# Sample queries of a hybrid decoder's attention heads: products in column groups with one summing product, and state update halves as steps of their own

## The chip, the core and the metric

The kernel runs as one program on one NeuronCore of one Trainium2 chip. The metric is device time of one execution in microseconds. Before the change the median of three runs is 1480.26 us (1478.24 to 1480.42).

Five engines run their own instruction streams and wait for each other on semaphores: TensorE (PE, matrix products into PSUM, with weight loads listed apart as PEld), VectorE (DVE), ScalarE (ACT), GpSimd (POOL) and SyncE (SP, which issues most DMAs).

## The reference, cut to what matters

One decoder layer with four parallel branches reads RMSNorm(x) through one input projection; two of the branches are attention-like with matrix states, mLSTM (heads 0 to 3 in the kernel's count) and retention (heads 4 to 7). There are 1024 prompt tokens, handled in 8 chunks of 128 per head, and 8 sample sequences of 4 tokens each (32 sample rows), each with its own 128x128 state per head. For the samples of a retention head:

```
sc = einsum('blhd,bshd->bhls', q, k) * decay
intra = einsum('bhls,bshe->blhe', sc, v)
inter = einsum('blhd,bhde->blhe', q, S) * q_dec
S_new = S * c_dec + einsum('bshd,bshe->bhde', k * k_dec, v)
out = head_norm(intra + inter)
```

The mLSTM heads do the same with gates in place of the decays, carry a normaliser as a 129th state column, and divide by max(|den|, exp(-m)) before the head norm (mean and variance over the 128 channels of a row). All of it is float32.

## The kernel before, in words

**The plan.** `make_plan` writes one order of steps by hand, and every engine walks this same list (`walk`), doing those steps for which it has a handler. The backbone is large products on TensorE: a unit is one 128-column strip of the input projection, done in three blocks of 352 tokens (`blk`), each in two halves of twelve products (L1155 to L1157: three products for each of four 128-row pieces, since each f32 operand is split into a high and a low part). After each half, a "slot", the plan may put small steps: `phase` takes a table from slot number to steps. `late` moves a gate unit ("z") into third place of a phase. At the end of a unit the plan also puts a weight split (`split`, ScalarE and, one slot later, `low` on VectorE: L1936).

**The steps of a head** come from `attention(hd)`, 15 lists that a table spreads over the slots: `a` and `b` for the 8 chunks, `as` (transposes and scores of the sample rows, and on VectorE the expanded sample values `vx`, L2408), then `bs1`, `pn`, `bs2`, `pr`, an empty place and `pt` twice.

**The sample step `bs1`.** On TensorE (L1343 to L1354): the intra product into `pb[0:32]`, then eight products, one per sample sequence. `qm` holds the 32 sample queries eight times, zero outside the four columns of that sequence; each product multiplies one such 128x32 block with that sequence's state `smp[:, i]`, and all eight accumulate in the same 32 PSUM rows (L1345). Then, in the same step, the first half of the state update (`state_half`, L1353 and L1354: the sum of outer products for four sequences). ScalarE scales the inter part into `t1` (L1622), VectorE adds the intra part (L2445, signal `num_done`) and at once updates four states in place (L2438, signal `upd_done`).

**The rest.** `pn` on VectorE takes the 8 chunks and the sample rows in one go: for heads 0 to 3 the denominators (L2460 to L2464) and nine scalings (L2467), then nine statistics (L2471) and nine aggregations (L2474), signal `var_done`. `bs2` is the second state half; TensorE waits there for `upd_done` of the first, because both halves use the same PSUM columns. `pr`: ScalarE takes a root (L1626, with a table load before it), VectorE a reciprocal and a shift (L2480, L2482); each then scales its chunks (ScalarE four, L1629; VectorE five, L2487). `pt` transposes the rows back on TensorE (L1367, L1371), and VectorE multiplies them into the gate `zs` (L2498). POOL stores the updated states after `bs2` and loads the next head's.

Of the kernel before, what the change touches and what calls it, by code (L numbers as in the profile page):

```python
# [36 lines left out]
P = 128  # L37
# [36 lines left out]
def make_plan():  # L74
# [28 lines left out]
    def attention(hd):  # L103
        t = [[("a", hd, 0)]]
        t += [[("b", hd, c - 1), ("a", hd, c)] for c in range(1, CH)]
        t += [[("b", hd, CH - 1), ("as", hd)], [("bs1", hd), ("pn", hd)], [("bs2", hd)],
              [("pr", hd)], [], [("pt", hd, 0)], [("pt", hd, 1)]]
        return t
# [25 lines left out]
    for h in range(1, 4):  # L134
        if h == 1:
            phase(mlstm(1), {x: step for x, step in zip((1, 3, 5, 6, 8, 9, 11, 12, 14, 15, 16, 17, 19, 21, 22), attention(0))})
        else:
            phase(late(mlstm(h), z(h - 1)), spread(attention(h - 1), 0, 2.05))
    for h in range(4):

        steps = attention(h + 3)
        tasks = spread(steps[:6], 0, 2)
        for x, step in zip((12, 13, 14, 15, 17, 18, 19, 22, 23), steps[6:]):
# [9 lines left out]
    for x, step in zip((0, 1, 2, 4, 5, 6, 8, 9, 11, 13, 15, 16, 17, 18, 19), attention(7)):  # L153
        tasks.setdefault(x, []).extend(step)
# [390 lines left out]
def attn(hd, c):  # L545
    return hd * (CH + 1) + c


def hybrid_step(nc, xT, xtok, ngain, wa, wg, wi, wb, wo, vec, fg, gbias, c1, c2, decay, rot, ah, chist, m0, st,
                y, sa_p, sa_s, sc_p, sc_s, o_p, o_s, om_p, om_s):  # L550
    ctx = ExitStack()
    with ctx:
# [87 lines left out]
        den = sb("den", [P, CH + 1])  # L640
        shift = sb("shift", [P, CH + 1])
        att_end = spot[0]

# [165 lines left out]
        pb_ready = sem("pb_ready")  # L809
        t1_ready = sem("t1_ready")  # L810
        num_done = sem("num_done")
        qkv_act = sem("qkv_act")
# [275 lines left out]
        def _(pe):  # L1088
# [248 lines left out]
            def bs1(hd):  # L1337
                e, n = width(hd), attn(hd, CH)
                pe.wait_ge(kv_ready, n + 1)
                pe.wait_ge(sw_ready, n + 1)  # L1340
                pe.wait_ge(num_done, n)
                pe.wait_ge(smp_in, 16 * (hd + 1))
                pe.matmul(pb[0:NS, 0:e], sw[0:NS, 0:NS], v1[0:NS, 0:e], start=True, stop=True)  # L1343
                for i in range(NB):
                    pe.matmul(pb[0:NS, P + 1:P + 1 + e], qm[:, NS * i:NS * i + NS], smp[:, i, 0:e], start=(i == 0), stop=(i == NB - 1))  # L1345

                pe.wait_ge(vx_ready, hd + 1)
                state_half(hd, 0)

# [5 lines left out]

            def bs2(hd):
                pe.wait_ge(upd_done, 2 * hd + 1)
                state_half(hd, 1)

# [20 lines left out]
            def lnv(b):  # L1380
# [3 lines left out]

            walk({"blk": blk, "prod": prod, "pblk": pblk, "m0": m0, "m3": m3, "m4": m4, "m5": m5, "m6": m6, "m7": m7, "mws": mws,
                  "a": a, "b": b, "as": as_, "bs1": bs1, "bs2": bs2, "pt": pt, "lnm": lnm, "lnv": lnv})


# [34 lines left out]
        def _(act):  # L1423
# [193 lines left out]
            def bs1(hd):  # L1617
                inter, _, _ = head(hd)
                e = width(hd)
                act.wait_ge(upd_ready, 2 * hd + 1)  # L1620
                act.wait_ge(num_done, attn(hd, CH))
                act.activation(t1[0:NS, 0:e], pb[0:NS, P + 1:P + 1 + e], ACT.Copy, scale=inter(CH)[0:NS]).then_inc(t1_ready, 1)  # L1622

# [151 lines left out]
        def _(pool):  # L1775
# [39 lines left out]

            def upd(hd):

                pool.wait_ge(upd_done, 2 * hd + 2)
                pool.dma_start(o_s[hd], smp[:, :, :]).then_inc(smp_out, 16)  # L1819
                pool.wait_ge(cn_final, 2 * hd + 2)  # L1820
                pool.dma_start(o_p[hd], cn[hd % 2][:, :]).then_inc(cn_out[hd % 2], 16)
                if hd < 7:
                    pool.wait_ge(smp_out, 16 * (hd + 1))
                    pool.dma_start(smp[:, :, :], st[hd + 1]).then_inc(smp_in, 16)
# [81 lines left out]
            def m6():  # L1906
# [6 lines left out]

            walk({"blk": blk, "split": split, "m6": m6, "m7": m7, "bs2": upd, "pr": pr, "pt": pt, "spill": spill, "comb_split": comb_split, "t4": t4,
                  "osplit": osplit, "ext_out": state_out, "hist": hist, "ahist": ahist_load})
# [8 lines left out]
        def _(dve):  # L1924
# [45 lines left out]
            dve.wait_ge(ident_in, 16)  # L1970
            TT(sel[:, :], ident[0:IFW, 0:IFC], ident[0:IFW, IFW - IFC:IFW], ALU.add).then_inc(sel_ready, 1)
            dve.wait_ge(hl_dve, 9)

# [438 lines left out]
            def b(hd, c):  # L2412
                n, e = attn(hd, c), width(hd)
                dec = head(hd)[2](c)

                dve.wait_ge(t1_ready, n + 1)
                s = cn[hd % 2]
# [23 lines left out]

            def bs1(hd):
                n, e = attn(hd, CH), width(hd)
                dve.wait_ge(t1_ready, n + 1)
                own(TT(rt[0:NS, CH, 0:e], t1[0:NS, 0:e], pb[0:NS, 0:e], ALU.add))  # L2445
                own.wait()
                dve.sem_inc(num_done, 1)
                state_half(hd, 0)

            def bs2(hd):  # L2450
                state_half(hd, 1)

            def pn(hd):

                rows = [(c, P) for c in range(CH)] + [(CH, NS)]
                if hd < 4:
                    dcol = rt[:, :, P:P + 1]
                    exm = ex[:, 1, :].rearrange("p (c h) -> p c h", h=4)[:, :, hd:hd + 1]
                    d3 = den[:, :].unsqueeze(2)
# [4 lines left out]
                    own(dve.reciprocal(den[:, :], den[:, :]))  # L2464
# [10 lines left out]
                own.wait()  # L2475
                dve.sem_inc(var_done, 1)

# [108 lines left out]
            def fin_first(part):  # L2586
                for i in range(2):
# [4 lines left out]
            walk({"low": low, "fin": fin_first, "blk": blk, "prod": prod, "pblk": pblk, "comb": comb, "comb4": comb4, "tap_a": tap_a, "tap_s": tap_s, "m1": m1, "m2": m2, "m3": m3, "m4": m4, "m5": m5, "m6": m6, "m7": m7, "mw": mw, "mws": mws,  # L2592
                  "a": a, "b": b, "as": as_, "bs1": bs1, "bs2": bs2, "pn": pn, "pr": pr, "pt": pt, "tap": tap,
                  "ln0": ln0, "ln1": ln1, "ln1b": ln1b, "ln2": ln2, "ln3": ln3})
# [143 lines left out]
```

## Time and profile before

| what | us |
|---|---|
| median of three runs | 1480.26 |
| the profiled execution | 1478.4 |
| its span, first to last instruction | 1476.6 |
| TensorE busy | 1458.7 (99%) |
| VectorE busy | 914.5 (62%) |
| ScalarE busy | 520.1 (35%) |
| POOL busy | 580.5 (39%) |

TensorE's products are pipelined: the duration of one record is longer than the distance from its start to the next one's, so a stretch of TensorE's work is measured from start to start. In timeline rows, the text in square brackets at the end is the idle time of the engine before that row and what ended it.

### The profile page before, as it was taken

What the parts mean: (1) busy time and instruction counts of PE and PEld (TensorE: products, weight loads), DVE (VectorE), ACT (ScalarE), POOL (GpSimd) and SP (SyncE); (2) the same over time, 40 slices, a digit from 0 to 9 for tenths busy, and PEclk for the clock granted to TensorE, in tenths of its full rate; (3) what the DMA queues carried; (4) which work ended last, traced back from release to release, by engine and by line L of the source; (5) the groups of instructions that cost most, each with busy time, mean ns of one, the idle gap of its engine ahead of it and who ended that gap; (6) DMA issues with size and microseconds to landing.
All of it is one profiled execution on the core that took longest, in us unless ns stands there. A gap on an engine that the chain in (4) does not pass through costs nothing.

```text
span 1476.6 us, 26706 instructions
## 1 busy us (share of the span) xinstructions
PE 1458.7 (99%) x10318; PEld 1420.6 (96%) x10318; DVE 914.5 (62%) x1786; ACT 520.1 (35%) x1071; POOL 580.5 (39%) x456
## 2 busy tenths in 40 slices
PE   8999999999999999999999999999999999999998
PEld 8999999999999999999999999999999999999786
DVE  6455352556666665677977878867656324885542
ACT  6342333333334345333333342334454422220221
POOL 1000000000011021787777767776777844662100
PEclk9999999999999999999999999999999999999999
DMA  8120222212021121322223221222222476754222
GB/s 316 44 87 29 89 67 80 74 44 91 30 91 62 58 80 50 106 92 91 67 94 95 87 81 68 73 102 88 95 81 102 148 238 207 234 159 149 109 83 78
DMA packets 65527, 148.37 MB, mean 100 GB/s; under 512 B 7976, under 2 KB 36920, under 8 KB 65272
## 3 DMA queue, kind: packets, MB, share of 16 engines
q1 hardware_dynamic: 58008, 120.06, 24.3%
q0 software_dynamic: 6192, 22.27, 4.2%
q10 hardware_dynamic: 1200, 4.33, 0.7%
q8 instruction: 82, 1.34, 0.4%
q14 instruction: 45, 0.37, 0.1%
HBM read 110.99 MB, written 35.64 MB: 99 GB/s over the span
## 4 chain that ended last, share of the span: by engine, by line
PE 88%; DVE 5%; DMA 2%; POOL 2%; issue 1%; ACT 1%; SPq 0%; DVEq 0%; ACTq 0%; POOLq 0%
PE bank L1204 11%; PE bank L1206 11%; PE bank L1205 11%; PE bank L1155 9%; PE bank L1157 9%; PE bank L1156 9%; PE bank L1222 4%; PE bank L1223 4%; PE bank L1224 4%; PE bank L1416 1%; PE bank L1417 1%; PE bank L1418 1%; PE sums_ps L1312 1%; PE sums_ps L1327 1%; PE sums_ps L1331 1%
## 5 line engine op out<-in xcount | busy, mean ns | idle before, releaser
L1155 PE MATMUL bank<-h_hi,w_hi 128*128 128x352 f32 x960 | 319.4, 333 | 1.2 <-POOL w_lo L1802 1.0
L1157 PE MATMUL bank<-h_hi,w_lo 128*128 128x352 f32 x960 | 309.2, 322 | 0.0
L1156 PE MATMUL bank<-h_lo,w_hi 128*128 128x352 f32 x960 | 308.4, 321 | 0.0
L1204 PE MATMUL bank<-h_hi,t_hi 128*128 128x264 f32 x896 | 256.2, 286 | 0.0
L1205 PE MATMUL bank<-h_lo,t_hi 128*128 128x264 f32 x896 | 254.6, 284 | 0.0
L1206 PE MATMUL bank<-h_hi,t_lo 128*128 128x264 f32 x896 | 254.1, 284 | 0.0
L1802 POOL TENSOR_TENSOR t_lo<-stage,t_hi 128x512 fp32r<-128x512 f32 x144 | 194.7, 1355 | 139.5 <-ACT t_hi L1458 139.4
L1204 PE MATMUL bank<-c_hi,t_hi 128*128 128x264 f32 x672 | 191.3, 285 | 2.1 <-DVE part L2073 2.1
L1206 PE MATMUL bank<-c_hi,t_lo 128*128 128x264 f32 x672 | 191.0, 284 | 0.0
L1205 PE MATMUL bank<-c_lo,t_hi 128*128 128x264 f32 x672 | 190.3, 283 | 0.0
L1155 PEld LDWEIGHTS bank<-h_hi,w_hi 128*128 128x128 f32 x960 | 180.5, 188 | 2.9 <-POOL w_lo L1802 1.3
L1156 PEld LDWEIGHTS bank<-h_lo,w_hi 128*128 128x128 f32 x960 | 181.1, 189 | 0.0
L1157 PEld LDWEIGHTS bank<-h_hi,w_lo 128*128 128x128 f32 x960 | 180.3, 188 | 0.0
L1458 ACT ACTIVATE t_hi<-stage 128x512 fp32r<-128x512 f32 x144 | 90.9, 632 | 225.0 <-PE bank L1224 103.4
L1204 PEld LDWEIGHTS bank<-h_hi,t_hi 128*128 128x128 f32 x896 | 168.4, 188 | 0.8 <-issue 0.2
L1205 PEld LDWEIGHTS bank<-h_lo,t_hi 128*128 128x128 f32 x896 | 168.5, 188 | 0.5
L1206 PEld LDWEIGHTS bank<-h_hi,t_lo 128*128 128x128 f32 x896 | 168.5, 188 | 0.0
L2511 DVE SCALAR_TENSOR_TENSOR sums_ps<-ext,vc,sums_ps 128x1024 f32<-128x1024 f32 x116 | 149.1, 1285 | 13.3 <-ACT sums_ps L1715 9.7
L1819 POOL DMA_DIRECT2D out_o_s<-smp x8 | 4.4, 555 | 385.3 <-DVEq L2440 385.3
L1802 POOL TENSOR_TENSOR t_lo<-wsum,t_hi 128x512 fp32r<-128x512 f32 x84 | 111.0, 1323 | 81.2 <-ACT t_hi L1458 81.1
L1204 PEld LDWEIGHTS bank<-c_hi,t_hi 128*128 128x128 f32 x672 | 126.3, 188 | 2.7 <-issue 2.6
L1206 PEld LDWEIGHTS bank<-c_hi,t_lo 128*128 128x128 f32 x672 | 126.4, 188 | 0.0
(369 smaller groups left out, 2879.2 us busy)
## 6 DMA issues: line engine op xcount, KB each, us to landing
stage<-in_wa SPq DMA_DIRECT2D x64, 512.0 KB, 3.3
piece<-g_rows SPq DMA_DIRECT2D x96, 176.0 KB, 2.7
stage<-in_wg SPq DMA_DIRECT2D x32, 512.0 KB, 3.5
g_rows<-sgt SPq DMA_DIRECT2D x120, 132.0 KB, 1.9
o_raw<-o_rows SPq DMA_DIRECT2D x16, 528.0 KB, 6.2
stage<-in_wb SPq DMA_DIRECT2D x32, 256.0 KB, 2.8
xt<-in_xT SPq DMA_DIRECT2D x6, 704.0 KB, 12.7
o_rows<-zs POOLq DMA_DIRECT2D x8, 528.0 KB, 3.0
```

The lines of the kernel that those rows point to most:

```text
L1155: pe.matmul(out, hi, h_hi[:, k, tok(b)], start=(k == 0), stop=False)
L1156: pe.matmul(out, hi, h_lo[:, k, tok(b)], start=False, stop=False)
L1157: mm = pe.matmul(out, lo, h_hi[:, k, tok(b)], start=False, stop=(k == KD - 1))
L1204: pe.matmul(out, hi, a_hi(k), start=(first and k == 0), stop=False, skip_group_check=True)
L1205: pe.matmul(out, hi, a_lo(k), start=False, stop=False, skip_group_check=True)
L1206: mm = pe.matmul(out, lo, a_hi(k), start=False, stop=(k == 3), skip_group_check=True)
L1222: pe.matmul(out, hi, o_hi[n][:, k, tok(b)], start=(k == 0), stop=False)
L1223: pe.matmul(out, hi, o_lo[n][:, k, tok(b)], start=False, stop=False)
L1224: mm = pe.matmul(out, lo, o_hi[n][:, k, tok(b)], start=False, stop=(k == 3))
L1458: act.activation(dst_of(item)[0], split_src(item), ACT.Copy).then_inc(hi_done, 1)
L1802: pool.tensor_tensor(lo, split_src(item), hi.bitcast(F32), ALU.subtract).then_inc(lo_done, 1)
L2511: own(dve.scalar_tensor_tensor(cc[g][:, 0:TP] if k == CW - 1 else conv_ps, ext[g % 2][:, k:k + TP], vc[:, g, V_CW + k:V_CW + k + 1], conv_ ...
```

## The change

The eight query products go to four groups of 32 PSUM rows (`pb[32g:32g+32]`, g = i mod 4), two products accumulating in each group. ScalarE copies all 128 rows to `t1` and the intra part to `rt`. A new step `bsum` on TensorE multiplies `t1` with `sel4`, a 128x32 matrix of four stacked identities, which sums the four groups; VectorE then scales the sum and adds the intra part in one instruction, which now gives `num_done`.

The state halves leave `bs1` and become steps `st` 0 and 1. The first waits for the expanded values and for `num_done` of the sample rows; the second, as before, for the first half's `upd_done`. `pn` is cut in two: part 0 for the eight chunks stands with `bs1`, part 1 for the sample rows with `bsum`. The steps' slots move a little. `sel4` is made at the start by three additions on VectorE. POOL's store of the states hangs on the second half.

```diff
@@ attention(hd)
-        t += [[("b", hd, CH - 1), ("as", hd)], [("bs1", hd), ("pn", hd)], [("bs2", hd)],
-              [("pr", hd)], [], [("pt", hd, 0)], [("pt", hd, 1)]]
+        t += [[("b", hd, CH - 1), ("as", hd)], [("bs1", hd), ("pn", hd, 0)], [("bsum", hd), ("pn", hd, 1)],
+              [("pr", hd), ("st", hd, 0)], [("st", hd, 1)], [("pt", hd, 0)], [("pt", hd, 1)]]
@@ slots of the 15 steps: head 0, heads 3 to 6 (the last nine), head 7; heads 1 and 2 stay
-(1, 3, 5, 6, 8, 9, 11, 12, 14, 15, 16, 17, 19, 21, 22)
+(1, 3, 5, 6, 8, 9, 11, 12, 14, 15, 17, 18, 19, 21, 22)
-(12, 13, 14, 15, 17, 18, 19, 22, 23)
+(12, 13, 14, 15, 17, 18, 20, 22, 23)
-(0, 1, 2, 4, 5, 6, 8, 9, 11, 13, 15, 16, 17, 18, 19)
+(0, 1, 2, 4, 5, 6, 8, 9, 11, 13, 14, 15, 16, 18, 20)
@@ TensorE
                 for i in range(NB):
-                    pe.matmul(pb[0:NS, P + 1:P + 1 + e], qm[:, NS * i:NS * i + NS], smp[:, i, 0:e], start=(i == 0), stop=(i == NB - 1))
-
-                pe.wait_ge(vx_ready, hd + 1)
-                state_half(hd, 0)
+                    g = NS * (i % 4)
+                    mm = pe.matmul(pb[g:g + NS, P + 1:P + 1 + e], qm[:, NS * i:NS * i + NS], smp[:, i, 0:e], start=(i < 4),
+                                   stop=(i >= 4))
+                mm.then_inc(groups_done, 1)
+
+            def bsum(hd):
+                e = width(hd)
+                if hd == 0:
+                    pe.wait_ge(sel4_ready, 1)
+                pe.wait_ge(groups_ready, hd + 1)
+                pe.matmul(pb[0:NS, P + 1:P + 1 + e], sel4[:, :], t1[:, 0:e], start=True, stop=True).then_inc(sum_ready, 1)
-            def bs2(hd):
-                pe.wait_ge(upd_done, 2 * hd + 1)
-                state_half(hd, 1)
+            def st_(hd, half):
+                if half == 0:
+                    pe.wait_ge(vx_ready, hd + 1)
+                    pe.wait_ge(num_done, attn(hd, CH) + 1)
+                else:
+                    pe.wait_ge(upd_done, 2 * hd + 1)
+                state_half(hd, half)
@@ ScalarE, bs1
-                act.wait_ge(upd_ready, 2 * hd + 1)
+                act.wait_ge(groups_done, hd + 1)
                 act.wait_ge(num_done, attn(hd, CH))
-                act.activation(t1[0:NS, 0:e], pb[0:NS, P + 1:P + 1 + e], ACT.Copy, scale=inter(CH)[0:NS]).then_inc(t1_ready, 1)
+                own(act.activation(t1[:, 0:e], pb[:, P + 1:P + 1 + e], ACT.Copy))
+                own(act.activation(rt[0:NS, CH, 0:e], pb[0:NS, 0:e], ACT.Copy))
+                own.wait()
+                act.sem_inc(groups_ready, 1)
@@ POOL, state store
-            def upd(hd):
-
+            def upd(hd, half):
+                if half == 0:
+                    return
                 pool.wait_ge(upd_done, 2 * hd + 2)
@@ VectorE, at the start
+            own(TT(sel4[:, :], ident[:, 0:NS], ident[:, NS:2 * NS], ALU.add))
+            for g in range(2, 4):
+                own.wait()
+                own(TT(sel4[:, :], sel4[:, :], ident[:, g * NS:(g + 1) * NS], ALU.add))
+            own.wait()
+            dve.sem_inc(sel4_ready, 1)
@@ VectorE
-            def bs1(hd):
-                n, e = attn(hd, CH), width(hd)
-                dve.wait_ge(t1_ready, n + 1)
-                own(TT(rt[0:NS, CH, 0:e], t1[0:NS, 0:e], pb[0:NS, 0:e], ALU.add))
+            def bsum(hd):
+                e, inter, out = width(hd), head(hd)[0](CH), rt[0:NS, CH, 0:width(hd)]
+                dve.wait_ge(sum_ready, hd + 1)
+                own(dve.scalar_tensor_tensor(out, pb[0:NS, P + 1:P + 1 + e], inter[0:NS], out, ALU.mult, ALU.add))
                 own.wait()
                 dve.sem_inc(num_done, 1)
-                state_half(hd, 0)
-
-            def bs2(hd):
-                state_half(hd, 1)
-
-            def pn(hd):
-
-                rows = [(c, P) for c in range(CH)] + [(CH, NS)]
+            def pn(hd, part):
+                rows = [(CH, NS)] if part else [(c, P) for c in range(CH)]
+                cs = slice(CH, CH + 1) if part else slice(0, CH)
...
-                dve.sem_inc(var_done, 1)
+                if part:
+                    dve.sem_inc(var_done, 1)
...
-                  "a": a, "b": b, "as": as_, "bs1": bs1, "bs2": bs2, "pn": pn, "pr": pr, "pt": pt, "tap": tap,
+                  "a": a, "b": b, "as": as_, "bsum": bsum, "st": state_half, "pn": pn, "pr": pr, "pt": pt, "tap": tap,
```

The diff writes out the slot tables alone, without the lines around them, and leaves out the new semaphores' names. In `pn`, the denominators are taken for the columns `cs`.

## Rows read from the trace of the kernel before

**Rows 1.** Page: TensorE's busy time (share) and instructions; granted clock in 40 slices.

```profile
PE 1458.7 (99%) x10318; PEld 1420.6 (96%) x10318; DVE 914.5 (62%) x1786; ACT 520.1 (35%) x1071; POOL 580.5 (39%) x456
...
PEclk9999999999999999999999999999999999999999
```

**Rows 2.** Waits of TensorE: us in total, times, longest.

```profile
PE sums_ps L1371 <- DVEq L2500: 1.9, 1, 1.9
```

**Rows 3.** Timeline, head 4's sample step, TensorE: start us, us, engine, line, instruction.

```profile
399.34 0.32 PE L1157 MATMUL bank<-h_hi,w_lo 128*128 128x352 f32 x1
...
399.93 1.94 PE L1345 MATMUL sums_ps<-smp,qm 128*32 128x128 f32 x16
401.80 0.45 PE L1353 MATMUL sums_ps<-vx,k 96*128 96x390 f32 x1
...
402.37 0.32 PE L1156 MATMUL bank<-h_lo,w_hi 128*128 128x352 f32 x1
```

**Rows 4.** Timeline around head 4's second state half, TensorE.

```profile
405.88 0.32 PE L1157 MATMUL bank<-h_hi,w_lo 128*128 128x352 f32 x1
...
406.50 0.33 PE L1156 MATMUL bank<-h_lo,w_hi 128*128 128x352 f32 x1
```

**Rows 5.** Timeline around head 4's lone sample transpose, TensorE.

```profile
418.37 0.32 PE L1156 MATMUL bank<-h_lo,w_hi 128*128 128x352 f32 x1
418.53 0.32 PE L1157 MATMUL bank<-h_hi,w_lo 128*128 128x352 f32 x1
418.78 0.24 PE L1371 MATMUL sums_ps<-cst,rt 32*128 32x32 f32 x1
...
419.22 0.32 PE L1156 MATMUL bank<-h_lo,w_hi 128*128 128x352 f32 x1
```

**Rows 6.** Timeline, head 0 from the sample step to `pr`, several engines.

```profile
133.93 0.32 PE L1157 MATMUL bank<-h_hi,w_lo 128*128 128x352 f32 x1
...
136.15 0.51 DVE L2005 COPY qkv<-bank 128x352 f32<-128x352 f32 x1
...
137.93 1.12 DVE L2438 SCALAR_TENSOR_TENSOR smp<-smp,decs,sums_ps 128x129 f32<-128x129 f32 x4
...
139.16 0.45 PE L1353 MATMUL sums_ps<-vx,k 96*128 96x390 f32 x1
139.21 0.17 DVE L2460 SCALAR_TENSOR_TENSOR den<-rt 128x9 f32<-128x9 f32 x1 [0.15 <-DVE smp L2438]
...
139.88 2.44 DVE L2467 SCALAR_TENSOR_TENSOR rt<-rt,den,so 128x128 f32<-128x128 f32 x9
...
142.35 1.84 DVE L2471 BATCH_NORM_STATS2 stat<-rt 128x6 f32<-128x128 f32 x9
...
144.22 0.71 DVE L2474 BATCH_NORM_AGGREGATE mv<-stat 128x2 f32<-128x6 f32 x9
...
145.02 0.31 ACT L1626 ACTIVATE rstd<-mv,sse 128x9 f32<-128x9 f32 x1 [0.89 <-DVEq L2476]
...
147.02 0.22 DVE L2480 RECIPROCAL rstd<-rstd 128x9 f32<-128x9 f32 x1
...
147.59 1.35 DVE L2487 TENSOR_SCALAR rt<-rt,rstd,shift 128x128 f32<-128x128 f32 x5 [0.15 <-DVE shift L2482]
```

**Rows 7.** Timeline of head 3, the same stretch.

```profile
339.63 0.32 PE L1157 MATMUL bank<-h_hi,w_lo 128*128 128x352 f32 x1
...
341.86 0.51 DVE L2022 TENSOR_TENSOR zs<-bank,sg 128x352 f32<-128x352 f32 x1
...
352.75 1.22 DVE L1936 TENSOR_TENSOR w_lo<-stage,w_hi 128x1024 fp32r<-128x1024 f32 x1
```

**Rows 8.** Timeline of head 7, the same stretch.

```profile
574.25 0.32 PE L1157 MATMUL bank<-h_hi,w_lo 128*128 128x352 f32 x1
...
581.17 0.47 ACT L1508 ACTIVATE sg<-bank 128x352 f32<-128x352 f32 x1 [3.02 <-PE bank L1157]
581.65 1.28 ACT L1626 ACT_TABLE_LOAD   x1
```

More of the change, by code:

```diff
@@ L135, in make_plan @@
         if h == 1:
-            phase(mlstm(1), {x: step for x, step in zip((1, 3, 5, 6, 8, 9, 11, 12, 14, 15, 16, 17, 19, 21, 22), attention(0))})
+            phase(mlstm(1), {x: step for x, step in zip((1, 3, 5, 6, 8, 9, 11, 12, 14, 15, 17, 18, 19, 21, 22), attention(0))})
         else:
@@ L142, in make_plan @@
         tasks = spread(steps[:6], 0, 2)
-        for x, step in zip((12, 13, 14, 15, 17, 18, 19, 22, 23), steps[6:]):
+        for x, step in zip((12, 13, 14, 15, 17, 18, 20, 22, 23), steps[6:]):
             tasks.setdefault(x, []).extend(step)
@@ L152, in make_plan @@
     tasks = {}
-    for x, step in zip((0, 1, 2, 4, 5, 6, 8, 9, 11, 13, 15, 16, 17, 18, 19), attention(7)):
+    for x, step in zip((0, 1, 2, 4, 5, 6, 8, 9, 11, 13, 14, 15, 16, 18, 20), attention(7)):
         tasks.setdefault(x, []).extend(step)
@@ L641, in hybrid_step @@
         shift = sb("shift", [P, CH + 1])
+        sel4 = sb("sel4", [P, NS])
         att_end = spot[0]
@@ L810, in hybrid_step @@
         t1_ready = sem("t1_ready")
+        sel4_ready = sem("sel4_ready")
+        groups_done = sem("groups_done")
+        groups_ready = sem("groups_ready")
+        sum_ready = sem("sum_ready")
         num_done = sem("num_done")
@@ L1385, in _ @@
             walk({"blk": blk, "prod": prod, "pblk": pblk, "m0": m0, "m3": m3, "m4": m4, "m5": m5, "m6": m6, "m7": m7, "mws": mws,
-                  "a": a, "b": b, "as": as_, "bs1": bs1, "bs2": bs2, "pt": pt, "lnm": lnm, "lnv": lnv})
+                  "a": a, "b": b, "as": as_, "bs1": bs1, "bsum": bsum, "st": st_, "pt": pt, "lnm": lnm, "lnv": lnv})
             ring = bank + [tb, pb]
@@ L1617, in bs1 @@
             def bs1(hd):
-                inter, _, _ = head(hd)
                 e = width(hd)
-                act.wait_ge(upd_ready, 2 * hd + 1)
+                act.wait_ge(groups_done, hd + 1)
                 act.wait_ge(num_done, attn(hd, CH))
-                act.activation(t1[0:NS, 0:e], pb[0:NS, P + 1:P + 1 + e], ACT.Copy, scale=inter(CH)[0:NS]).then_inc(t1_ready, 1)
+                own(act.activation(t1[:, 0:e], pb[:, P + 1:P + 1 + e], ACT.Copy))
+                own(act.activation(rt[0:NS, CH, 0:e], pb[0:NS, 0:e], ACT.Copy))
+                own.wait()
+                act.sem_inc(groups_ready, 1)
             def pr(hd):
@@ L1912, in m6 @@
                                nm_row[:, :].rearrange("r t -> (r t)").partition_broadcast(P)).then_inc(nm_spread, 16)
-            walk({"blk": blk, "split": split, "m6": m6, "m7": m7, "bs2": upd, "pr": pr, "pt": pt, "spill": spill, "comb_split": comb_split, "t4": t4,
+            walk({"blk": blk, "split": split, "m6": m6, "m7": m7, "st": upd, "pr": pr, "pt": pt, "spill": spill, "comb_split": comb_split, "t4": t4,
                   "osplit": osplit, "ext_out": state_out, "hist": hist, "ahist": ahist_load})
@@ L2414, in b @@
                 dec = head(hd)[2](c)
-                dve.wait_ge(t1_ready, n + 1)
+                dve.wait_ge(t1_ready, CH * hd + c + 1)
                 s = cn[hd % 2]
@@ L2440, in state_half @@
                 dve.sem_inc(upd_done, 1)
-            def bs1(hd):
-                n, e = attn(hd, CH), width(hd)
-                dve.wait_ge(t1_ready, n + 1)
-                own(TT(rt[0:NS, CH, 0:e], t1[0:NS, 0:e], pb[0:NS, 0:e], ALU.add))
+            def bsum(hd):
+                e, inter, out = width(hd), head(hd)[0](CH), rt[0:NS, CH, 0:width(hd)]
+                dve.wait_ge(sum_ready, hd + 1)
+                own(dve.scalar_tensor_tensor(out, pb[0:NS, P + 1:P + 1 + e], inter[0:NS], out, ALU.mult, ALU.add))
                 own.wait()
                 dve.sem_inc(num_done, 1)
-                state_half(hd, 0)
-            def bs2(hd):
-                state_half(hd, 1)
-            def pn(hd):
-                rows = [(c, P) for c in range(CH)] + [(CH, NS)]
+            def pn(hd, part):
+                rows = [(CH, NS)] if part else [(c, P) for c in range(CH)]
+                cs = slice(CH, CH + 1) if part else slice(0, CH)
                 if hd < 4:
-                    dcol = rt[:, :, P:P + 1]
-                    exm = ex[:, 1, :].rearrange("p (c h) -> p c h", h=4)[:, :, hd:hd + 1]
-                    d3 = den[:, :].unsqueeze(2)
+                    dcol = rt[:, cs, P:P + 1]
+                    exm = ex[:, 1, :].rearrange("p (c h) -> p c h", h=4)[:, cs, hd:hd + 1]
+                    d3 = den[:, cs].unsqueeze(2)
                     own(dve.scalar_tensor_tensor(d3, dcol, -1.0, dcol, ALU.mult, ALU.max))
@@ L2463, in pn @@
                     own.wait()
-                    own(dve.reciprocal(den[:, :], den[:, :]))
+                    own(dve.reciprocal(den[:, cs], den[:, cs]))
                     own.wait()
```

## The prediction

> **What bounds the kernel now.** Read the page's busy table first: TensorE is busy for 1458.7 of 1476.6 us [rows 1], so the end moves by what is added to or taken from TensorE's own sequence, and by the time it stands still. Then the waits of TensorE: the longest single one that can be moved is 1.9 us, before the last head's sample transpose L1371, for a VectorE step [rows 2]. Last, the timeline around each head's sample step. The stream of large products starts one every 0.16 us (418.37 to 418.53, [rows 5]), so a "slot" of the plan, twelve of them, lasts 1.92 us. What a small step costs is the gap it makes in that stream: from the start of the last large product before it to the start of the second one after it, less two pitches.
>
> By that measure today's sample step (intra product, eight query products, first state half) costs 402.37 - 399.34 - 0.32 = 2.71 us [rows 3]; a state half by itself 406.50 - 405.88 - 0.32 = 0.30 us [rows 4]; one lone 32-row transpose 419.22 - 418.53 - 0.32 = 0.37 us [rows 5]. A head pays 2.71 + 0.30 = 3.01 us, of which the query products are 401.80 - 399.93 = 1.87 us: 16 records, 0.117 us each, because every f32 product runs as two records [rows 3].
>
> **TensorE's own work after the change.** Call S the time of the eight products in column groups. The sample step keeps 2.71 - 0.30 - 1.87 = 0.54 us beside S. Both state halves cost 0.30 us each. The new summing product is a step alone in the stream: 0.37 us as the lone transpose, plus some 0.2 us since it has two records of 0.117 and the transpose one short one; 0.57 us (bounds 0.37, if only the switching counts, and 0.81, with another gap of 0.24). Together 1.71 + S against 3.01: a head gains 1.30 - S.
>
> No row shows products in different column groups side by side, so S is bounded. Serial: 1.87 us. All four at once: 4 x 0.117 = 0.47 us. Between: the two records of one product lie next to each other and use the same group. If records start in program order, the second must wait for the first, and only the next product's first record can run beside it: 8 x 0.117 + 0.117 = 1.05 us. I take that, since [rows 3] show a steady pair per product; it gains 0.25 us a head.
>
> The Trainium skill, "TensorEngine Tiling (Array Packing)", section Theoretical Speedup, promises up to 4x for a small dimension of 32 or less; the estimate by it is the 0.47 us end. Against it stands "TensorE: Matmul & The Clock Gate", Part 3, whose products start and end in strict program order; with two records a product that makes the middle case. No run here shows either.
>
> **The waits that the new order adds.** The plan's step after the sum now reads: `pr`, then first state half. TensorE has no `pr`; VectorE has both and takes them in that order. So VectorE first waits for ScalarE's square root, scales five chunks, and only then updates the first half of the state; TensorE waits for that update before its second state half. Before, VectorE updated the first half ahead of the statistics. Also new: the first half waits for the summed rows, behind which every later large product is queued on TensorE. The chain on VectorE, head by head, with the parts' durations from [rows 6]: denominators 0.67 us (139.21 to 139.88), nine scalings 2.44, nine statistics 1.84, nine aggregations 0.71, the whole of `pr` 1.92 (147.02 to 147.59 + 1.35), a completion wait 0.15, four state updates 1.12, from their end to TensorE's start 0.11 (139.05 to 139.16), and 0.31 for the root.
>
> Head 0. VectorE is free at 136.66. Part 0 for eight chunks: 0.67 + (8/9)(2.44 + 1.84 + 0.71) + 0.15 = 5.3, to 142.0. The block copy of its slot 0.53 (0.51 there), to 142.5; the sum's multiply-add with its wait 0.43 (estimate: one of the four updates, 0.28, and 0.15), to 143.0; part 1 one short row of each operation and four waits, 1.4, to 144.4. Now the weight subtraction of the unit that has just ended stands ahead of `pr`, since `pr` has moved past the start of the next unit: 1.22 us [rows 7], to 145.6. `pr` and its wait to 147.7, four updates to 148.85, TensorE at 148.95, half done at 149.25. Before, the same slots ended at: stream end 134.09 plus 2.71 and 0.17 (an entry wait that stays), the half 0.30 and a wait before it of some 0.4 (139.16 where 134.09 + 2.88 + 1.92 = 138.89 was due, and a late weight load), four slots 7.68: 145.35. The loss is 3.9 us, whatever S is, because VectorE's chain doesn't depend on S.
>
> Head 3. VectorE free at 342.4 [rows 7]; the same chain, with a gate multiplication 0.5 in place of the copy, reaches TensorE at 354.75 and ends at 355.05. Before: 339.79 + 2.88 + 0.30 + five slots 9.6 = 352.57. Loss 2.5 us.
>
> Head 7 has one slot between all steps. TensorE ends the slot before the first half at 574.41 + 1.59 + 1.92 + 0.57 + 1.92 = 580.4; ScalarE then runs a sigmoid 0.47, the table load 1.28 that precedes each root, and the root 0.31 [rows 8], so 582.6 with hand-over. `pr` to 584.75, updates and release 586.0, half done 586.3. Before: 574.41 + 3.01 + 5.76 = 583.2. Loss 3.1 us; but its last transpose now stands two slots behind the first one's, not one, and the 1.9 us wait of [rows 2] goes: net 1.2.
>
> Heads 1 and 2 have two slots between the steps and no unit start in the way: `pr` and update end under a microsecond before TensorE asks. They gain 0.25 each. Heads 4 to 6 have no denominators: the chain is 2.8 us shorter than head 3's and ends about 0.15 us after TensorE asks, so they gain 0.1 each.
>
> Costed at nothing: ScalarE's two copies before the sum, under 0.47 each [rows 8] and 0.15 of wait, 1.1 in all inside a slot of 1.92 (uncovered, 1.1 a head); three adds of 32 columns at the start (0.17 each by the denominators' row, with waits 0 to 0.9 us, on VectorE, ahead of no product that waits for it); POOL's state store and next load, up to two slots later with the second half, where the next head wants them tens of us on. POOL's `pr` now issues its decay load before that store; what it waits for is done by then.
>
> Sum: 3.9 + 2.5 + 1.2 - 0.5 - 0.3 = +6.8 us. The profiled execution took 1478.4 us (span 1476.6), so 1485.2. The median of the three runs is 1480.26, 1.9 above it; I forecast between the frames, 1478.4 + 0.9 + 6.8 = 1486.
>
> **Rivals.** (a) Four groups at once, waits as said: heads 1 and 2 gain 0.83 each, heads 4 to 6 about 0.68 each since their chain follows TensorE's slot, head 7 loses 0.7: 3.9 + 2.5 + 0.7 - 2.0 - 1.7 = +3.4, 1482.7. For it: the products have separate weights and outputs. Against: the paired records. (b) The change doesn't do what it says, the groups run one behind the other: heads 1 and 2 lose 0.57 each, 4 to 6 about 0.7, head 7 two: 3.9 + 2.5 + 2.0 + 2.1 + 1.1 = +11.6, 1490.9. For it: the records of [rows 3] stand in line at 0.117, nothing overlaps there. (c) Faster: TensorE never waits at the second half. It decides where VectorE's chain fits under TensorE's slots: in head 0 it would have to end 3.7 us sooner, in head 3 2.5. Then eight heads gain 2.0, and 1.9 + 0.4 of today's waits go: 1478.4 + 0.9 - 4.3 = 1475 (1470 with four at once). Against: VectorE's rows leave no gap that long. (d) The long waits, 3.7 us in head 0 and 3.5 in head 7, are about twice that of [rows 2], around which the granted clock stayed at full speed, 2.4 GHz, as it did in every slice [rows 1]; if it fell to the lower level, 1.2 GHz, for a slot after each, 1.9 us more twice: 1490.
>
> **How the numbers follow.** Forecast 0.42, (a) 0.20, (b) 0.20, (c) 0.12, (d) 0.06. Range 1481.5 to 1491.5: from just under (a) to just over (b), leaving out (c) and tails. A change under 0.2% (3 us) can't be told from none. Faster: three quarters of (c), 0.09. Same: the rest of (c) and half of (a), 0.13. Slower: 0.78.
>
> **What would show it.** TensorE waiting for VectorE's updates before L1353 of the second halves in heads 0, 3 and 7, by 3.7, about 1.8 and 3 us; none in 1 and 2. VectorE's `pr` ahead of the first four updates. The query products in about 1.05 us. No wait at L1371. Wrong if the halves start unhindered, or if the wait stands at the sum instead.

## The result and the profile after

| what | before | after |
|---|---|---|
| median, us | 1480.15 (6 runs, 1478.24 to 1480.42) | 1488.38 (6 runs, 1487.09 to 1489.94) |
| ratio | | 1.0061, 95% interval 1.0050 to 1.0072 |
| profiled execution, us | 1478.4 | 1488.6 |
| its span, us | 1476.6 | 1486.8 |

The change costs 8.2 us between the medians and 10.2 us between the two profiled spans. The forecast was 1486.0 with a range of 1481.5 to 1491.5. The time lies in the range, but part of the way there was another one.

The page after, the rows that answer [rows 1], with busy time, share and instructions:

```profile
PE 1459.2 (98%) x10334; PEld 1415.5 (95%) x10334; DVE 916.2 (62%) x1801; ACT 519.6 (35%) x1079; POOL 578.8 (39%) x456
...
PEclk9999999999999999999999999999999999999999
```

TensorE is busy 0.5 us more and the span is 10.2 us longer, so on balance the loss is time in which TensorE stood still. Its busy time stays level because two things about cancel in it: shorter products, and stretches at a lower clock, both shown below. The waits of TensorE after (us in total, times, longest), against [rows 2]:

```profile
PE sums_ps L1366 <- DVEq L2467: 8.3, 6, 3.5
PE bank L1209 <- DVE part L2100: 3.8, 3, 2.9
PE sums_ps L1366 <- DVEq L2475: 3.3, 3, 1.4
```

L1366 is a state half. L2467 tells it that VectorE has updated the first half, L2475 that the summed rows are done. The 1.9 us wait of the last transpose is gone, and 11.6 us of waits before state halves have come. L1209 is a product of the convolution stage after the last head; it waits for the partial sum of VectorE (L2100). Before, the same wait (there L1204 for L2073) came to 2.1 us:

```profile
PE bank L1204 <- DVE part L2073: 2.1, 3, 1.1
```

Head 4's sample step on TensorE, against [rows 3]:

```profile
406.51 0.32 PE L1162 MATMUL bank<-h_hi,w_lo 128*128 128x352 f32 x1
406.79 0.37 PE L1348 MATMUL sums_ps<-v,sw 32*32 32x128 f32 x2
407.09 0.65 PE L1351 MATMUL sums_ps<-smp,qm 128*32 128x128 f32 x16
407.67 0.43 PE L1160 MATMUL bank<-h_hi,w_hi 128*128 128x352 f32 x1
407.94 0.32 PE L1161 MATMUL bank<-h_lo,w_hi 128*128 128x352 f32 x1
```

The same 16 records take 407.67 - 407.09 = 0.58 us from their start to the next product's, against 1.87. The step costs 407.94 - 406.51 - 0.32 = 1.11 us; it cost 2.71 with a state half in it.

Head 0, VectorE, against [rows 6] (idle time and what ended it in brackets):

```profile
141.05 0.65 DVE L2499 BATCH_NORM_AGGREGATE mv<-stat 128x2 f32<-128x6 f32 x8
141.73 0.52 DVE L2032 COPY qkv<-bank 128x352 f32<-128x352 f32 x1
142.40 0.34 DVE L2473 SCALAR_TENSOR_TENSOR rt<-sums_ps,ex,rt 32x129 f32<-32x129 f32 x1
...
144.51 1.23 DVE L1957 TENSOR_TENSOR w_lo<-stage,w_hi 128x1024 fp32r<-128x1024 f32 x1
145.66 0.21 DVE L2506 RECIPROCAL rstd<-rstd 128x9 f32<-128x9 f32 x1
...
146.22 1.36 DVE L2513 TENSOR_SCALAR rt<-rt,rstd,shift 128x128 f32<-128x128 f32 x5 [0.15 <-DVE shift L2508]
147.73 1.12 DVE L2465 SCALAR_TENSOR_TENSOR smp<-smp,decs,sums_ps 128x129 f32<-128x129 f32 x4
```

And TensorE in the same head, behind it:

```profile
145.10 0.32 PE L1162 MATMUL bank<-h_hi,w_lo 128*128 128x352 f32 x1
148.96 0.45 PE L1366 MATMUL sums_ps<-vx,k 96*128 96x390 f32 x1 [3.55 <-DVEq L2467]
...
150.69 0.50 PE L1161 MATMUL bank<-h_lo,w_hi 128*128 128x352 f32 x1
150.99 0.50 PE L1162 MATMUL bank<-h_hi,w_lo 128*128 128x352 f32 x1
```

One sees the norm (L2506 to L2513) ahead of the four updates (L2465), and TensorE standing 3.55 us until they are done. Then the large products start 0.30 us apart instead of 0.16. The windows view says why (stretch, its length, busy time of TensorE, its weight loads, VectorE, ScalarE and GpSimd, then the granted clock as a share of full speed in the third column from the end):

```profile
148.90:150.20 1.30, 1.24 (x8) 1.24 (x9) 0.69 (x3) 0.00 (x0) 0.00 (x0) 1.00 0.00 0
150.20:153.60 3.40, 3.40 (x13) 3.40 (x13) 0.44 (x2) 0.00 (x0) 1.11 (x2) 0.50 0.40 160
...
631.50:634.90 3.40, 3.40 (x18) 3.40 (x17) 2.28 (x5) 0.94 (x2) 3.26 (x4) 0.50 0.00 0
```

After the wait in head 0, and again after the wait at L1209, the granted clock is half of full speed: 1.2 GHz, for 3.4 us each. The slices of [rows 1] and of the page after all show 9, which is 90% or more: a stretch of 3.4 us doesn't show in a slice of 37. In before, the windows view gives 1.00 from 4.2 to 1471 us.

The ledger of the whole, by the measure of the prediction (gap between the large products' starts less two pitches, summed over the sample steps of all eight heads), with half of TensorE's busy time at 1.2 GHz as the clock's share. All are differences to the profile of before, in us; stretches at 1.2 GHz ahead of 100 us (serial groups, and before with the transposes later, have one) and in the last 8 us (all have one) are left out. "Median" is the difference to the median of before on the same chip.

| kernel | span | eight heads | L1209 | clock | sum | median |
|---|---|---|---|---|---|---|
| after | +10.2 | +5.4 | +1.7 | +3.4 | +10.5 | +8.2 |
| swap, all heads | +4.8 | -2.5 | +5.4 | +1.6 | +4.5 | +4.4 |
| swap, head 0 | +4.0 | +3.4 | -0.3 | 0 | +3.1 | +3.3 |
| serial groups | +16.5 | +12.9 | -0.4 | +3.4 | +15.9 | +17.2 |
| paired groups | +13.1 | +5.5 | +1.5 | +6.5 | +13.5 | +12.0 (one run) |
| after, early split | +7.6 | +5.4 | 0.0 | +1.7 | +7.1 | +6.5 |
| swap, early split | -2.9 | -2.5 | -0.2 | 0 | -2.7 | -4.0 |
| the same, later slots | -1.6 | -3.8 | +1.0 | +1.7 | -1.1 | -1.5 |
| the same, later slots in heads 0 and 3 | -5.4 | -6.1 | +0.4 | 0 | -5.7 | -7.1 |
| before, transposes later | +8.5 | -2.0 | +6.4 | +2.7 | +7.1 | +6.3 |
| before, both | -1.2 | -0.5 | -0.4 | 0 | -0.9 | -1.6 |

The three terms account for every kernel's span within 1.4 us, and within 0.9 us but for one. In that one, before with the transposes later, 1.3 us lie ahead of head 0 (its sample step begins after the product at 135.26 instead of 133.93). A span is that of one execution; before's was 1.7 us under its median.

### The profile page after: what moved, and what is told of

Read it like the earlier page. It is cut to its first block, busy times and chain, and to the rows that moved or that the text cites. A ratio compares the mean times of both kernels' runs of the same rounds, so it can differ in the third digit from the quotient of the medians.

```text
span 1486.8 us, 26784 instructions
## 1 busy us (share of the span) xinstructions
PE 1459.2 (98%) x10334; PEld 1415.5 (95%) x10334; DVE 916.2 (62%) x1801; ACT 519.6 (35%) x1079; POOL 578.8 (39%) x456
## 4 chain that ended last, share of the span: by engine, by line
PE 85%; DVE 8%; DMA 2%; ACT 2%; POOL 2%; issue 2%; SPq 0%; DVEq 0%; ACTq 0%; POOLq 0%
PE bank L1209 11%; PE bank L1211 11%; PE bank L1210 11%; PE bank L1160 9%; PE bank L1162 9%; PE bank L1161 9%; PE bank L1227 4%; PE bank L1228 4%; PE bank L1229 4%; PE bank L1433 1%; PE bank L1435 1%; PE bank L1434 1%; PE sums_ps L1317 1%; PE sums_ps L1332 1%; PE sums_ps L1336 1%
## 5 line engine op out<-in xcount | busy, mean ns | idle before, releaser
L1209 PE MATMUL bank<-h_hi,t_hi 128*128 128x264 f32 x896 | 256.3, 286 | 0.0
L1209 PE MATMUL bank<-c_hi,t_hi 128*128 128x264 f32 x672 | 191.9, 286 | 3.8 <-DVE part L2100 3.8
L1209 PEld LDWEIGHTS bank<-h_hi,t_hi 128*128 128x128 f32 x896 | 168.6, 188 | 0.7 <-issue 0.2
L2537 DVE SCALAR_TENSOR_TENSOR sums_ps<-ext,vc,sums_ps 128x1024 f32<-128x1024 f32 x116 | 149.0, 1284 | 16.5 <-ACT sums_ps L1734 12.9
L1209 PEld LDWEIGHTS bank<-c_hi,t_hi 128*128 128x128 f32 x672 | 126.9, 189 | 4.5 <-issue 4.4
L1210 PEld LDWEIGHTS bank<-c_lo,t_hi 128*128 128x128 f32 x672 | 126.9, 189 | 0.1
```

What stands on the lines that cost most here:

```text
L1209: pe.matmul(out, hi, a_hi(k), start=(first and k == 0), stop=False, skip_group_check=True)
L1210: pe.matmul(out, hi, a_lo(k), start=False, stop=False, skip_group_check=True)
L2537: own(dve.scalar_tensor_tensor(cc[g][:, 0:TP] if k == CW - 1 else conv_ps, ext[g % 2][:, k:k + TP], vc[:, g, V_CW + k:V_CW + k + 1], conv_ ...
```

## The experiments

Theory: the loss in the heads is VectorE's order, the norm ahead of the first state half. The main rival: it is the products themselves. Line numbers are those of after unless said otherwise.

**Swap, all heads.** The state half goes ahead of the norm in the plan's step.

```diff
-              [("pr", hd), ("st", hd, 0)], [("st", hd, 1)], ...
+              [("st", hd, 0), ("pr", hd)], [("st", hd, 1)], ...
```

> The changed kernel with one step's two parts exchanged: the first state half ahead of `pr`, so that VectorE updates the four states before it waits for ScalarE's root. Theory (the order on VectorE costs the time): the wait before the second half falls from 3.55 us to about 1.7 in head 0 (part 1 and the weight subtraction still stand ahead) and to nothing in heads 3 to 7; the waits of the first half for the sum (1.4, 1.6, 0.7 us in heads 0, 3, 7) stay; the clock stays at 2.4 GHz after head 0. That takes 2.1 + 2.1 + 2.4 + 1.3 + 0.2 of waits and 1.6 of slow clock away: about 9.5 us, 1479 us or a little under the kernel before. Rival (the extra steps and switches on TensorE are the cost): the time stays within 2 us of the changed kernel's 1488.

Measured: 1483.91 us (1483.2 to 1484.94), ratio 1.0032 (1.0019 to 1.0044). The heads gave what was expected: their steps cost 34.4 us instead of 42.3, and the stretch at 1.2 GHz after head 0 is gone. But only 4.5 us reached the end (3.8 by the ledger's medians), since the wait at L1209 grew to 6.55 us. VectorE, GpSimd and TensorE there, in order of time:

```profile
614.53 5.28 DVE L2255 TENSOR_TENSOR t4f<-t4f,h_lo 128x528 f32<-128x528 f32 x1
```
```profile
613.88 0.94 POOL L1891 DMA_DIRECT2D ext<-in_chist  x1
614.82 0.55 POOL L1896 DMA_DIRECT2D ahist<-in_ah  x1
615.39 3.86 POOL L1868 TENSOR_TENSOR h_lo<-t4f,h_hi 128x528 fp32r<-128x528 f32 x3
```
```profile
624.77 0.56 PE L1209 MATMUL bank<-c_hi,t_hi 128*128 128x264 f32 x1 [6.55 <-DVE part L2100]
```

One VectorE operation of 0.71 us lasted 5.28: it began at 614.53, beside GpSimd's two DMA issues and three products, and ended at 619.81, 0.56 after the last of these. The partial sum that TensorE wants stands behind it on VectorE. In before the same operation ran from 614.64 to 616.33, 0.89 us ahead of GpSimd's products (617.22):

```profile
614.64 1.69 DVE L2228 TENSOR_TENSOR t4f<-t4f,h_lo 128x528 f32<-128x528 f32 x1
```

The Trainium skill, "SBUF — State Buffer", section "SBUF: two separate sides", says that a VectorE instruction with two operands in SBUF and a GpSimd instruction that reads SBUF need the same pair of ports, which one of them holds for a whole instruction while the other stands. The 5.28 us agree in kind; they show a longer hold than one instruction, three products and perhaps the issues before them. That the ports are the cause is not shown here, only that the operation lasts this long beside these products.

**Swap in head 0 alone.**

```diff
+              ([("st", hd, 0), ("pr", hd)] if hd == 0 else [("pr", hd), ("st", hd, 0)]), [("st", hd, 1)], ...
```

> The same exchange in head 0 alone. Theory: its second-half wait falls by 2.1 us, and since it is then about 1.7 us the granted clock does not fall behind it, which gives 1.6 us more: 3.7 us under the changed kernel, about 1484.5; waits in heads 3 and 7 stay at 2 to 2.5 us. Rival (the clock's fall after head 0 has another cause than the long wait): the slow stretch is still there, and the gain is 2.1 us.

Measured: 1482.75 us (1481.37 to 1484.94), ratio 1.0024 (1.0015 to 1.0033), 5.6 below after (5.0 by the ledger's medians) where 3.7 to 3.9 was expected. The heads gave only 2.0 (42.3 to 40.3), since a wait of 1.5 us for the first half's update stays in head 0. The rest is the ledger's other two columns: no stretch at 1.2 GHz, and 0.8 us at L1209 instead of 2.9. Swapping one head thus came out 1.2 us ahead of swapping all eight, though their intervals overlap.

**Serial groups.** All eight products write group 0; the sum reads that one group.

```diff
-                    g = NS * (i % 4)
+                    g = 0
...
-                pe.matmul(..., sel4[:, :], t1[:, 0:e], ...)
+                pe.matmul(..., sel4[0:NS, :], t1[0:NS, 0:e], ...)
```

> The changed kernel with all eight query products in one group of 32 rows again, accumulating (the copy and the summing product take 32 rows); all steps and slots stay. The products take 1.87 us in place of about 0.5. Theory (VectorE's chain sets the second halves of heads 0 and 3): these two heads end at the same distance from their sample step, their waits for the sum are shorter by what the products take longer; heads 1 and 2 lose 1.3 us each, heads 4 to 6 about 1.3, since their chain follows a TensorE slot, head 7 about 0.5: 7 us more than the changed kernel, 1495. Rival (TensorE alone counts): 8 x 1.35, 10.8 us more, 1499.

Measured: 1496.71 us (1494.87 to 1499.74), ratio 1.0125 (1.0110 to 1.0141); heads +12.9 against +5.4. Six heads pay 1.2 to 1.3 us each, the whole of what the products lost; heads 0 and 3 pay nothing, since there the wait for VectorE swallows it.

**Paired groups.** Neighbours share a group, `i // 2` instead of `i % 4`.

> The changed kernel with two neighbouring products in each group (group i // 2 in place of i mod 4), so that four records in a row use one group. If TensorE starts records of different groups out of their program order, or the order of groups does not matter, the 16 records still take about 0.58 us from the first to the next large product. If records start strictly in program order and overlap only where neighbours differ, the stretch grows to over 1.2 us, and heads 1 and 2 lose 0.6 us or more each.

Measured: 1491.53 us in one run. What it has above after is the clock's share (6.5 us against 3.4), not the heads' (5.5 against 5.4). The products of head 5 in the timeline, first with paired and then with serial groups:

```profile
466.65 0.67 PE L1351 MATMUL sums_ps<-smp,qm 128*32 128x128 f32 x16
467.25 0.43 PE L1160 MATMUL bank<-h_hi,w_hi 128*128 128x352 f32 x1
```
```profile
470.92 1.94 PE L1351 MATMUL sums_ps<-smp,qm 128*32 128x128 f32 x16
472.79 0.43 PE L1160 MATMUL bank<-h_hi,w_hi 128*128 128x352 f32 x1
```

0.60 us paired, 1.87 serial, and 0.58 in after: the overlap doesn't depend on the order of the groups. Short windows of the same line alone show it record by record (length, busy time with the records in it, clock), paired and then serial:

```profile
466.60:466.75 0.15, 0.10 (x4) 1.00 0.00 0
```
```profile
470.90:471.00 0.10, 0.08 (x1) 1.00 0.00 0
```

Four records begin within 0.10 us of the first start where serially one does. The program's first four records belong to the first two products, which share a group here. As records of one group start 0.117 us apart on average in the serial run, the four that start together should lie in four groups, so some start ahead of older ones that wait. The spacing says the same: in head 5 the four start at 0, 13, 27 and 40 ns here, where each group has four records in a row in the program, and at 0, 6, 13 and 19 ns in after, where it has two. Records carry no group's name: this is inferred.

**After with the early split.** The last of the three splits of the combined state moves from slot 18 to 16 of the last attention phase (the others from 14 and 16 to 14 and 15), ahead of GpSimd's weight sums.

```diff
-        tasks.setdefault(14 + 2 * c, []).append(("comb_split", 3, c))
+        tasks.setdefault(14 + c, []).append(("comb_split", 3, c))
```

> The changed kernel with the early split alone (norm still ahead of the state half). Theory: the split removes a wait only where VectorE's combining runs into GpSimd's products; in the changed kernel the combining was done at 622.0, before those products began (624.58), and the wait of 2.87 us at L1209 came from the late landing of the last gate store; so no change, 1487 to 1489 (1485 if the store happens to land in 2 us). Rival: the early split is worth the 7 to 8 us here too that it was worth behind the swap: 1480 to 1481.

Measured: 1486.5 us (1485.48 to 1488.89), ratio 1.0051 (1.0035 to 1.0066). As expected, the split does little here. What differs is the wait at L1209, 1.15 us instead of 2.87. In after, ScalarE waited long for the landing of the last gate store. ScalarE and TensorE of after, and the transfers from 619.0 to 623.4 (queue, packets, MB, share; then KB and us from issue to landing):

```profile
618.60 0.47 ACT L1562 ACTIVATE gp<-bank 128x352 f32<-128x352 f32 x1 [3.35 <-PE bank L1162]
...
623.43 0.39 ACT L1684 ACTIVATE part<-bank 128x264 f32<-128x264 f32 x1 [3.32 <-DMA g_rows<-gp]
```
```profile
630.18 0.36 PE L1209 MATMUL bank<-c_hi,t_hi 128*128 128x264 f32 x1 [2.87 <-DVE part L2100]
```
```profile
q8 instruction: 1, 0.02, 2.5%
...
g_rows<-gp SPq DMA_DIRECT2D x1, 176.0 KB, 4.2
```

The one packet of the instruction queue is a load of 16 KB that began at 620.21 and held its DMA engine for 1.73 us; the store's last packets ended at 622.74. In the three profiles in which that load began 0.3 us into this store (after, paired groups, later slots) the landing took 4.2, 4.0 and 3.4 us. Where it began in the store's last 0.3 us (after with the early split, and the last kernel below) it took 2.4 and 2.9, and where it began at the store's end (swap, swap in head 0, serial groups, swap with the early split) 2.0 to 2.2. In before, where it came 2.7 us after the store's landing, the store took 2.1. No run moved the load by itself, so this stays a matching of times.

**Swap with the early split.** Both edits.

> The kernel of the swap run (state half ahead of the norm in every head) with one step moved: the last of the three splits of the combined state (comb_split 3, 2) goes from slot 18 to slot 16 of the last attention phase, ahead of GpSimd's weight sums, the others from 14 and 16 to 14 and 15. Theory: the swap's missing gain sits at one wait of the convolution stage (L1209, 6.55 us at 624.77): VectorE's last combining operation lasted 5.28 us there instead of 0.71, because three GpSimd products (615.39 to 619.25) ran beside it; the combining began only at 600.24 since GpSimd's third split stood behind the weight sums. With the split first, the combining runs some 7 us sooner, the wait falls to 0.6 to 1 us, and the second stretch at 1.2 GHz (621.2 to 628.1, about 1.6 us) goes too: 1483.9 less 5.8 less 1.6 = 1476.5. Rival: TensorE merely reaches that stage too soon and the taps wait for the gate stores all the same; then the wait stays at 4 us or more and the time at 1481 or more.

Measured: 1475.76 us (1475.09 to 1477.82), ratio 0.9975 (0.9966 to 0.9985). The first and the last combining operation, and the product that waited:

```profile
592.27 0.71 DVE L2251 TENSOR_TENSOR t4f<-c_hi,c_lo 128x528 f32<-128x528 f32 x1 [0.34 <-DVE zs L2524]
...
608.55 0.71 DVE L2255 TENSOR_TENSOR t4f<-t4f,h_lo 128x528 f32<-128x528 f32 x1
```
```profile
618.53 0.36 PE L1209 MATMUL bank<-c_hi,t_hi 128*128 128x264 f32 x1 [0.94 <-DVE part L2100]
```

The combining is over nearly 5 us before GpSimd's products begin (613.93), the wait is 0.94 us, and there is no stretch at 1.2 GHz but for the end's last 5 us. The theory stands that the wait came from the held operation; the rival fell.

**Before with the last transposes later.** One slot number of before, head 7's second transposes from 19 to 20, which takes away the wait of [rows 2] alone.

```diff
-    for x, step in zip((0, 1, 2, 4, 5, 6, 8, 9, 11, 13, 15, 16, 17, 18, 19), attention(7)):
+    for x, step in zip((0, 1, 2, 4, 5, 6, 8, 9, 11, 13, 15, 16, 17, 18, 20), attention(7)):
```

> The kernel before with one number changed: head 7's second transposes at slot 20 instead of 19. Theory: the 1.9 us for which TensorE waited there is a third cost of the old slots, which the change removed by its new slots and not by its new steps; 1480.2 less 1.9 = 1478.3. Rival: the step behind it waits instead and nothing is won, 1480.

Measured: 1486.01 us (1485.22 to 1486.88), ratio 1.0039 (1.0023 to 1.0054): 6 us slower, and neither theory. The wait went (heads -2.0). But the kernel then ran into the same held operation; VectorE, GpSimd and the wait, with the line numbers of before:

```profile
616.05 5.29 DVE L2226 TENSOR_TENSOR t4f<-h_hi,t4f 128x528 f32<-128x528 f32 x1
```
```profile
616.90 3.87 POOL L1847 TENSOR_TENSOR h_lo<-t4f,h_hi 128x528 fp32r<-128x528 f32 x3
```
```profile
PE bank L1204 <- DVE part L2073: 8.5, 3, 7.5
```

7.5 us of one wait, and 10.2 us at 1.2 GHz, which begin 2.6 us into that wait and hold 5.3 us of TensorE's work. So the step that turns a gain of 2 us into a loss of 6 lies in the kernel before too, and the change is not its cause.

**Before with both**, the later transposes and the early split:

> The kernel before with head 7's second transposes at slot 20 and the third split of the combined state at slot 16 (as in the two runs above): the part of their gain that doesn't need the change. Theory: 1.9 from the transposes and 0.3 from the wait of the convolution stage (there set by the gate store, ScalarE at 614.22): 1478. If it comes to 1476 or less, the four groups bring nothing that slots alone don't.

Measured: 1478.14 us (1477.19 to 1478.72), ratio 0.9987 (0.9978 to 0.9996). The early split is worth 7.9 us there (1486.01 to 1478.14). The time is the expected one, but not for the expected reason: the heads gained 0.5 us and not 1.9, since a new wait came ahead of head 7's first transposes. VectorE's five scalings took 4.06 us instead of 1.35 (in before 584.77 to 586.12):

```profile
584.57 4.06 DVE L2487 TENSOR_SCALAR rt<-rt,rstd,shift 128x128 f32<-128x128 f32 x5 [0.15 <-DVE shift L2482]
```
```profile
588.74 0.66 PE L1367 MATMUL sums_ps<-cst,rt 128*128 128x128 f32 x4 [1.27 <-DVEq L2490]
```

Two of the five lasted 1.93 and 1.44 us instead of 0.34; each ended 0.09 us after a GpSimd product (586.67 and 588.29). It is the same kind of meeting in another place. The two slot edits alone bring 1.6 us; the groups with the swap and the same split bring 4.0. As this run has that wait, the 2.4 us between them are no clean price of the products.

**Later slots.** The swap and the early split, and the state halves later: head 0 in slots 19 and 21 (from 18 and 19), head 3 in 19 and 21 (from 18 and 20), head 7 in 16 and 18 (from 15 and 16), with the transposes moved to match.

> The same, and the state halves put into later slots where the swap run still waited: head 0 first half from slot 18 to 19, second from 19 to 21, transposes at 22 and 23; head 3 halves at 19 and 21 instead of 18 and 20; head 7 halves at 16 and 18 instead of 15 and 16, its first transposes at 19 instead of 18. Theory (every remaining loss in the heads is a wait for VectorE's chain): the steps of the eight heads cost 34.44 us in the swap run and 8 x 3.49 = 27.9 without a wait, so up to 6.5 less: 1476.5 less 5 = 1471 to 1472 (some of the later slots may wait at the transposes). Rival: time saved ahead of 600 us is given back at the convolution stage, whose work on GpSimd starts with a transfer; then no better than 1475.

Measured: 1478.28 us (1475.69 to 1479.65), ratio 0.9986 (0.9978 to 0.9995), where 1471 to 1472 was expected. In head 7 the second half's update fell behind the weight subtraction, and the stores of the states behind GpSimd's weight sums, so the combining waited for the last of them:

```profile
586.95 1.09 PE L1384 MATMUL sums_ps<-cst,rt 128*128 128x128 f32 x8 [3.24 <-DVEq L2467]
```
```profile
598.61 1.69 DVE L2251 TENSOR_TENSOR t4f<-c_hi,c_lo 128x528 f32<-128x528 f32 x1 [8.17 <-DMA out_o_p<-cn]
```

Heads 0 and 3 did fall, to 4.1 and 4.6 us from 6.9 and 5.4.

**Later slots in heads 0 and 3 alone.**

> The swap with the early split, and the later slots of the slots run in heads 0 and 3 alone; head 7 keeps the slots of the change. In the slots run head 7's second half at slot 18 put its update behind the weight subtraction, so the transposes waited 3.2 us; heads 0 and 3 there cost 4.13 and 4.59 us instead of 6.85 and 5.39. Theory: the gain of these two heads, 2.7 and 0.8, reaches the end: 1475.8 less 3.5 = 1472.3. Rival: the last gate store lands late again (about 1.5 to 2 us and a stretch at 1.2 GHz), since where the 16 KB instruction load falls moves with everything; then 1474 to 1476.

Measured: 1472.96 us (1472.27 to 1473.58), ratio 0.9955 (0.9942 to 0.9967): the fastest version, 7.1 us below before and 15.4 below after. Between 100 and 600 us the only waits of TensorE that the view lists are

```profile
PE sums_ps L1384 <- DVEq L2467: 1.0, 2, 0.7
PE sums_ps L1366 <- DVEq L2475: 0.7, 1, 0.7
```

## Why the prediction was right, and where not

- **What bounds.** Right: TensorE's order of work sets the end, and every loss is a wait in it or a slower clock.
- **S, the time of the products: the step that failed.** The prediction took 1.05 us, on the ground that the two records of a product lie next to each other and use one group. It measured 0.58, close to the lower end of 0.47. The paired run puts four records of one group in line and still takes 0.60, so the second record of a product held up its own group and not the others. Of the up to 4x in the Trainium skill, "TensorEngine Tiling (Array Packing)", section Theoretical Speedup, 3.2x came (1.87 / 0.58). The strict program order in the Trainium skill, "TensorE: Matmul & The Clock Gate", Part 3, did not bind products in different groups, as far as the paired run's starts tell.
- **The summing product.** 0.53 to 0.54 us against 0.57, right.
- **Head 0.** TensorE was due at 148.95 and started at 148.96; VectorE's chain was right at each link to 0.3 us (sum's end due 143.0, part 1 begins 142.89; weight subtraction's end due 145.6, `pr` begins 145.66). The loss was put at 3.9 and is +3.9 in the measure of the gaps, with the faster products swallowed by the wait, as the prediction said.
- **The first half.** Its own wait for the summed rows (1.2, 1.4 and 0.7 us in heads 0, 3 and 7, the 3.3 us at L2475) stood in no term of the sum. It costs nothing in after, since TensorE would have waited that much longer at the second half; behind the swap it stays.
- **Heads 3 and 7.** Head 3's sample step begins 343.70 - 339.63 = 4.07 us later than before; less that, TensorE started at 359.25 - 4.07 = 355.18 where 354.75 was due. The loss is 3.0 against 2.5. In head 7 it is 591.84 - (580.59 - 574.25) = 585.50 where 586.0 was due, the transposes' wait is gone as foreseen, and the loss is 0.8 against 1.2.
- **Heads 1, 2 and 4 to 6.** A gain of 0.64 and 0.3 each against 0.25 and 0.1: from S, less a wait of 0.4 in heads 4 to 6 that TensorE's earlier arrival uncovers. All heads: +5.4, between the +6.8 of the forecast and the +3.4 of rival (a).
- **Rivals.** (a) had the products right. (b) is what the serial run shows in the heads (+12.9 against its +11.6). (c) asks that TensorE never wait at the second half; the swap comes near it (heads -2.5, one wait of 1.5 us left in head 0), the last kernel, later slots in heads 0 and 3 alone, nearer (-6.1). Of (d), given 0.06, half came: the clock fell after head 0's wait, not after head 7's 2.34 us.
- **What was missing.** 4.8 us of the 10.2 lie outside the heads: 1.7 at the convolution stage's wait and the rest, 3.4 by the ledger, at 1.2 GHz. The prediction shifted the rest of the kernel as one block; there it isn't one, since GpSimd's part and a transfer keep their own time. That S was taken too long and this left out worked against each other; that the forecast came within 2.4 us is luck in that part.

So the change is slower for the place of the norm first of all, as forecast, and not for what it does to the products. The norm's place costs 7.9 us in the heads, of which the swap alone brings some 4 to the end; the other half is lost again at the convolution stage. With the norm behind the state half and the split early, the same products make the kernel 4.0 us faster than before (slots alone bring 1.6), with two heads' slots moved 7.1.

## What to carry to other kernels

Move a step in a shared plan only after listing, engine by engine, what its neighbours in that slot put ahead of it: here two words in one list cost TensorE 8 us, and swapping them gave it back in the heads. When an edit early in a kernel changes when a later stage begins, look there for a pair of VectorE and GpSimd operations that just miss each other; a gain of 2 us turned into a loss of 6 by such a meeting, so measure edits one by one and read the stage after them.

## What the runs showed of the hardware

- Products of 32 columns in four column groups, in f32 with two records each, run side by side: 16 records in 0.58 us against 1.87, whether neighbours share a group or not.
- A VectorE operation with two operands in SBUF lasted 5.28 and 5.29 us (0.71 alone) beside two DMA issues of GpSimd and three products in a row, in two kernels, and ended 0.6 us after the last product. Beside other GpSimd products it takes 1.6 to 1.9, and gets in between them. Why it didn't get in between these three stays open. VectorE's scalings of 0.34 us were stretched too, to 1.93 and 1.44 (before with both); beside two DMA issues alone they were not (before, 584.77 to 586.12).
- The granted clock fell after long waits of TensorE, but not after each: after head 0's wait of 3.6 us in after, not after the same wait in after with the early split, where it fell behind head 3's of 1.8 us. The windows of that run:

```profile
150.20:153.60 3.40, 3.40 (x23) 3.40 (x23) 0.93 (x4) 0.00 (x0) 1.11 (x2) 1.00 0.29 119
...
359.40:362.80 3.40, 3.40 (x13) 3.40 (x12) 0.44 (x2) 0.46 (x1) 1.06 (x2) 0.50 0.43 160
```

Each such stretch of 3.4 us costs some 1.6 us. Which wait brings it could not be told from these traces.
